# Two transformer layers on one core: order of loads, bias rows, squares and splits ahead of the first feed-forward block

## The edit

The small loads (`rel` and `selector`, each twice, for partitions 0 to 32 and 64 to 96) and `x` are issued ahead of the modulation's slots. The bias rows are computed for pairs of heads, one on partitions 0 to 32 and one on 64 to 96, and ScalarE's copies stand between its squares. The sums of squares move from VectorE to GpSimd. VectorE works six slots, then the reciprocal, then two slots, without waiting for the broadcast. The first block is split in halves, the second one in quarters by ScalarE and GpSimd during the modulated norm. TensorE has 12 warming matmuls after the broadcast and 15 after the second group's columns, instead of 3. The stores of the bias rows go from ScalarE's queue to SyncE's, and the loads of the later constants come after them.

```diff
@@ -176,9 +176,9 @@
         with ExitStack() as s:
-            selector = alloc(s, "selector", [33, NDIST])
-            rel = alloc(s, "rel", [33, 8])
-            relb = alloc(s, "relb", [33, 8, P])
+            selector = alloc(s, "selector", [97, NDIST])
+            rel = alloc(s, "rel", [97, 8])
+            relb = alloc(s, "relb", [97, 8, P])
             biasrow = [alloc(s, f"biasrow{h}", [P, NDIST]) for h in range(8)]
@@ -469,20 +470,31 @@
 
-            sp.wait_ge(rel_in, 16)
-            sp.wait_ge(sel_in, 16)
-            for b in range(4):
-                load_first(b)
+            for u in range(2):
+                sp.dma_start(rel[64 * u:64 * u + 32, :], ten["rel"]).then_inc(rel_in, 16)
+            sp.dma_start(selector[64:97, :], ten["selector"]).then_inc(sel_in, 16)
             sp.dma_start(x[:], ten["x"]).then_inc(x_in, 16)
-            for b in range(4, ADA_FIRST):
+            load_first(0)
+            load_first(1)
+            sp.dma_start(ident, ten["consts"][:, 0:P]).then_inc(ident_in, 16)
+            for b in range(2, ADA_FIRST):
                 load_first(b)
             load(0, 0)
             load(0, 1)
+            sp.wait_ge(brow_copied, 8)
+            for h in range(8):
+                sp.dma_start(scratch[h], biasrow[h][:]).then_inc(brow_out, 16)
+            next_load(1, 0)
+            next_ada(ADA_FIRST, 0)
+            next_ada(ADA_FIRST + 1, 1)
+            next_load(1, 1)
+            next_ada(ADA_FIRST + 2, 0)
             sp.dma_start(consts[:, P:], ten["consts"][:, P:]).then_inc(consts_in, 16)
-            next_ada(ADA_FIRST, 0)
+            for e, name in enumerate(("w2k", "w2v")):
+                sp.dma_start(w2[:, e], ten[name].rearrange("(i p) n -> p i n", p=P)).then_inc(w2_in, 16)
 
             late = (ADA_BLOCKS - ADA_FIRST) // 2
-            with sp.Fori(1, late) as p:
+            with sp.Fori(2, late) as p:
                 for k in range(2):
@@ -833,19 +845,33 @@
 
-            pe.wait_ge(sel_in, 16)
+            pe.wait_ge(sel_in, 32)
             pe.wait_ge(relb_ready, 1)
-            for h in range(8):
-                if h >= 2:
-                    pe.wait_ge(brow_copied, h - 1)
-                k = 2 * (h % 2)
-                mm(ps[:, k, :], relb[:, h, :], selector[:, 0:S])
-                mm(ps[:, k + 1, 0:NDIST - S], relb[:, h, :],
-                   selector[:, S:NDIST]).then_inc(brow_sum, 1)
+            for pair in range(4):
+                if pair >= 2:
+                    pe.wait_ge(brow_copied, 2 * pair - 2)
+                k = 4 * (pair % 2)
+                for first, end in ((0, S), (S, NDIST)):
+                    for u in range(2):
+                        rows = slice(64 * u, 64 * u + 33)
+                        last = mm(ps[:, k + 2 * u + first // S, 0:end - first],
+                                  relb[rows, 2 * pair + u, :], selector[rows, first:end])
+                last.then_inc(brow_sum, 1)
+            pe.wait_ge(brow_copied, 8)
+            begin_stats()
+            pe.wait_ge(sq_ready, DT)
+            add_columns(square[0])
+            add_columns(square[1], stop=True).then_inc(ms_ready, 1)
+            ada_columns(0)
             pe.wait_ge(ident_in, 16)
-            stats()
-            for g in range(2):
-                ada_columns(g)
+            pe.wait_ge(rinv_ready, 1)
+            for i in range(NT):
+                last = mm(ps[:, 5, i * P:i * P + P], rinv[:, i:i + 1].to_broadcast([P, P]), ident)
+            last.then_inc(rstd_ready, 1)
+            norms[0] += 1
+            keep_warm(4 * WARM)
+            ada_columns(1)
+            keep_warm(5 * WARM)
             ffn(0, AT["ffn1"], 0)
@@ -1148,9 +1174,11 @@
 
-            def prenorm(shift=None, first=0, end=DT):
+            def prenorm(shift=None, first=0, end=DT, after=None):
 
                 for t in range(first, end):
+                    if after is not None and t:
+                        after(t - 1)
                     act.wait_ge(normed_ready, count["normed"] + 1)
...
@@ -1255,31 +1291,46 @@
 
-            act.dma_start(selector[:], ten["selector"]).then_inc(sel_in, 16)
-            act.dma_start(rel[0:32, :], ten["rel"]).then_inc(rel_in, 16)
             act.dma_start(cols[:], ten["cols"]).then_inc(cols_in, 16)
-            act.dma_start(ident, ten["consts"][:, 0:P]).then_inc(ident_in, 16)
-            for e, name in enumerate(("w2k", "w2v")):
-                act.dma_start(w2[:, e], ten[name].rearrange("(i p) n -> p i n", p=P)).then_inc(w2_in, 16)
+            act.dma_start(selector[0:33, :], ten["selector"]).then_inc(sel_in, 16)
             act.wait_ge(cols_in, 16)
             fn(c_act[:], col("c", 0, DT), ACT.Silu).then_inc(c_ready, 1)
-            for h in range(8):
-                act.wait_ge(brow_sum, h + 1)
-                k = 2 * (h % 2)
-                fn(biasrow[h][:], ps[:, k:k + 2, :].rearrange("p a n -> p (a n)")[:, 0:NDIST]) \
-                    .then_inc(brow_copied, 1)
+
+            def bias_rows(pair):
+                act.wait_ge(brow_sum, pair + 1)
+                for u in range(2):
+                    k = 4 * (pair % 2) + 2 * u
+                    fn(biasrow[2 * pair + u][:], ps[:, k:k + 2, :].rearrange("p a n -> p (a n)")[:, 0:NDIST]) \
+                        .then_inc(brow_copied, 1)
+
             act.wait_ge(x_in, 16)
-            act.wait_ge(filled, 1)
-            for t in range(DT):
+            for t in range(3):
                 squares(t, x[:, t, :])
+            bias_rows(0)
+            squares(3, x[:, 3, :])
+            bias_rows(1)
+            squares(4, x[:, 4, :])
+            bias_rows(2)
+            squares(5, x[:, 5, :])
+            bias_rows(3)
+            squares(6, x[:, 6, :])
+            squares(7, x[:, 7, :])
             take_root()
-            hi(0, 0)
-            act.wait_ge(brow_copied, 8)
-            for h in range(8):
-                act.dma_start(scratch[h], biasrow[h][:]).then_inc(brow_out, 16)
+            act.wait_ge(raw_in[0], 16)
+            for u in range(2):
+                half = slice(4 * u, 4 * u + 4)
+                fn(w_hi[0][:, half, :], raw[0][:, half, :]).then_inc(split_hi if u else first_hi, 1)
+
+            def second_hi(t):
+                if t == 0:
+                    act.wait_ge(raw_in[1], 16)
+                if t < 4:
+                    pair = slice(2 * t, 2 * t + 2)
+                    fn(w_hi[1][:, pair, :], raw[1][:, pair, :]).then_inc(split_hi if t == 3 else second_quarter, 1)
+
             act.wait_ge(mods_ready, 1)
-            prenorm(mods[:, 0:8])
-            ffn(AT["ffn1"], x)
+            prenorm(mods[:, 0:8], after=second_hi)
+            ffn(AT["ffn1"], x, second_split=True)
 
@@ -1513,6 +1564,21 @@
         def _(pool):
+            for t in range(1, DT - 2):
+                pool.wait_ge(sq_ready, t + 1)
+                if t > 1:
+                    pool.wait_ge(sumsq_step, t - 1)
+                nc.gpsimd.tensor_tensor(sumsq[:], sumsq[:], square[t % 2][:], ALU.add).then_inc(sumsq_step, 1)
+            for t in range(4):
+                pool.wait_ge(split_hi if t == 3 else second_quarter, 2 if t == 3 else t + 1)
+                pair = slice(2 * t, 2 * t + 2)
+                if t == 3:
+                    pool.wait_ge(split_lo, 1)
+                ins = nc.gpsimd.tensor_tensor(w_lo[1][:, pair, :], raw[1][:, pair, :],
+                                              w_hi[1][:, pair, :].bitcast(F32), ALU.subtract)
+                if t == 3:
+                    ins.then_inc(split_lo, 1)
+
             def sum_square(t):
@@ -1609,7 +1675,7 @@
 
-            def prenorm(gain, shift=None):
+            def prenorm(gain, shift=None, begin=None):
 
@@ -1624,7 +1690,10 @@
                 for t in range(DT):
-                    if t >= 2:
+                    if begin is not None and t == 1:
+                        begin()
+                        low(0)
+                    if t >= 2 and (begin is None or t > 2):
                         low(t - 2)
@@ -1714,22 +1783,17 @@
             def ada_start(g):
-                if g in (2, 3):
+                if g < 4:
                     dve.wait_ge(ada_sum, g - 1)
-                elif g >= 4:
+                else:
                     dve.wait_ge(ada_folded, g - 3)
                 v.memset(ada_acc[g % 2][:], 0.0).then_inc(ada_zero, 1)
-                dve.wait_ge(ada_zero, g + 1)
+                dve.wait_ge(ada_zero, g - 1)
 
             def ada_block(g, i, k):
 
                 slot = ada_raw[k]
-                if g < 2:
-                    b = 4 * g + 2 * i + k
-                    dve.wait_ge(ada_first_in[b], 16)
-                    slot = ada_slots[b]
-                else:
-                    dve.wait_ge(ada_in[k], 16 * (2 * g + i - 3))
+                dve.wait_ge(ada_in[k], 16 * (2 * g + i - 3))
                 for u in range(2):
@@ -1737,6 +1801,31 @@
                                            op0=ALU.mult, op1=ALU.add).then_inc(ada_step, 1)
+
```

(107 more changed lines are left out.)

## The computation

```python
def first_block(x, c, w_ada, b_ada, g_ffn1, w1_gu, w1_down, ...):
    c_act = jax.nn.silu(c)
    for l in range(DEPTH):
        mods = jnp.split(c_act @ w_ada[l] + b_ada[l], N_MOD, axis=-1)
        sh1, sc1, gt1, sh2, sc2, gt2, sh3, sc3, gt3 = mods
        h = modulate(rms_norm(x, g_ffn1[l]), sh1, sc1)      # h * (1 + scale) + shift
        x = x + 0.5 * gt1[:, None, :] * swiglu(h, w1_gu[l], w1_down[l])
        ...                                                  # mixer, second swiglu, final norm

def head_bias(dist):                                         # used by the second block's sparse attention
    return rel_bias[:, rel_bucket(dist)].reshape(HKV, G, *dist.shape)
```

## Where the time went without the edit

| | |
|---|---|
| time, median of 3 | 2228.83 us |
| profiled execution, its own time | 2229.58 us |
| its span | 2227.8 us |
| mean granted TensorE clock | 0.977 |
| TensorE matmul busy | 2158.5 us (97%) |
| VectorE busy | 1159.8 us (52%) |
| ScalarE busy | 738.0 us (33%) |
| GpSimd busy | 22.7 us (1%) |
| DMA | 234.99 MB, mean 105 GB/s; first fortieth of the span 357 GB/s |

### One profiled run, no edit

How to read it: one execution, slowest core, us unless ns; L and a number is a source line. 1 busy time by engine, 2 the same in 40 slices (tenths; PEclk the granted TensorE clock), 3 DMA queues, 4 the chain that set the end, 5 groups by cost and what they waited for, 6 DMA issues and landing times.

```text
span 2227.8 us, 27596 instructions
## 1 busy us (share of the span) xinstructions
PE 2158.5 (97%) x10810; PEld 1760.2 (79%) x10810; DVE 1159.8 (52%) x1865; ACT 738.0 (33%) x1086; POOL 22.7 (1%) x17
## 2 busy tenths in 40 slices
PE   7999999999999999999999999998999999999997
PEld 5888888788887778788888888775688888888886
DVE  7766665644326765533333477675555444333335
ACT  3421212312323662331211244565433434212122
POOL 0000000000000000000000000000040000000000
PEclk9999999999999999999999999999989989999998
DMA  8555553222222112222222324210223112222221
GB/s 357 189 190 187 189 189 118 98 95 104 94 96 76 39 58 95 76 94 94 94 94 94 105 87 144 83 39 20 76 95 131 39 58 76 96 93 98 99 99 63
DMA packets 35314, 234.99 MB, mean 105 GB/s; under 512 B 4347, under 2 KB 4603, under 8 KB 7708
## 3 DMA queue, kind: packets, MB, share of 16 engines
q1 hardware_dynamic: 31968, 227.62, 28.4%
q10 hardware_dynamic: 3260, 6.19, 0.8%
HBM read 229.07 MB, written 4.72 MB: 105 GB/s over the span
## 4 chain that ended last, share of the span: by engine, by line
PE 91%; DVE 5%; ACT 2%; POOL 1%; issue 1%; POOLq 0%; DMA 0%; ACTq 0%; DVEq 0%
PE ps L513 90%; PE ps L767 2%; DVE w_lo L1563 1%; ACT w_hi L1110 1%; DVE act_lo L1620 1%; POOL x L1524 0%; DVE ada_acc L1737 0%; DVE act L1629 0%; DVE normed L1629 0%; DVE x L1638 0%; DVE normed L1636 0%; POOL sumsq L1520 0%; ACT L1110 0%; ACT pt L1110 0%; ACT square L1110 0%
## 5 line engine op out<-in xcount | busy, mean ns | idle before, releaser
L513 PE MATMUL ps<-act_hi,w_hi 128*128 128x512 f32 x1816 | 720.7, 397 | 9.3 <-DVE act_lo L1620 5.6
L513 PE MATMUL ps<-act_lo,w_hi 128*128 128x512 f32 x1816 | 710.5, 391 | 0.0
L513 PE MATMUL ps<-act_hi,w_lo 128*128 128x512 f32 x1816 | 710.5, 391 | 0.0
L1110 ACT ACTIVATE w_hi<-raw 128x2048 fp32r<-128x2048 f32 (+2 forms) x201 | 340.0, 1693 | 312.8 <-PE ps L513 308.4
L1563 DVE TENSOR_TENSOR w_lo<-raw,w_hi 128x2048 fp32r<-128x2048 f32 x167 | 382.7, 2291 | 77.7 <-ACT w_hi L1110 76.0
L513 PEld LDWEIGHTS ps<-act_hi,w_hi 128*128 128x128 f32 x1816 | 343.0, 189 | 90.0 <-issue 12.8
L513 PEld LDWEIGHTS ps<-act_hi,w_lo 128*128 128x128 f32 x1816 | 342.9, 189 | 72.9
L513 PEld LDWEIGHTS ps<-act_lo,w_hi 128*128 128x128 f32 x1816 | 343.4, 189 | 70.3 <-issue 1.0
L513 PE MATMUL ps<-hid_hi,w_hi 128*128 128x512 f32 x656 | 259.9, 396 | 1.8 <-DVE hid_lo L1862 1.8
L513 PE MATMUL ps<-hid_hi,w_lo 128*128 128x512 f32 x656 | 258.9, 395 | 0.0
L513 PE MATMUL ps<-hid_lo,w_hi 128*128 128x512 f32 x656 | 258.7, 394 | 0.0
(11 more groups left out here) (324 smaller groups left out, 2042.2 us busy)
## 6 DMA issues: line engine op xcount, KB each, us to landing
raw<-in_weights SPq DMA_DIRECT2D x176, 1024.0 KB, 4.9
ada_raw<-in_ada SPq DMA_DIRECT2D x30, 1024.0 KB, 4.9
ada_slot<-in_ada SPq DMA_DIRECT2D x6, 1024.0 KB, 11.1
bias_rows<-biasrow ACTq DMA_DIRECT2D x8, 320.0 KB, 6.7
x<-in_x SPq DMA_DIRECT2D x1, 2048.0 KB, 16.3
table<-bias_rows ACTq DMA_DIRECT2D x1, 2048.0 KB, 9.2
result<-x SPq DMA_DIRECT2D x8, 256.0 KB, 2.0
consts<-in_consts SPq DMA_DIRECT2D x1, 1088.5 KB, 29.2
```

What stands on the lines that cost most here:

```text
L513: return nc.tensor.matmul(out, lhsT, rhs, start=start, stop=stop)
L1110: return nc.scalar.activation(out, in_, func, **kw)
```

## Measured

The changed kernel took 2217.16 us (median of 4 runs, 2216.86 to 2218.48) against 2228.24 us beside it (4 runs, 2225.24 to 2229.88). The profiled execution took 2218.48 us with a span of 2216.5.

A forecast was written before the change was run, and what follows sets the result against it. TensorE (97% busy) bounds the kernel. Block 0 starts near 28 + 2.1 + 6.0 + 2.1 + 7.5 = 45.7 us and ends at 56.8; block 1 follows 5.4 us earlier: 2223.4 us, range 2219.5 to 2228.5.

The forecast's parts named there:

- That only work ahead of or between TensorE's blocks can be won, and that x should come early: Opening: TensorE is 97% busy, so gains lie outside its blocks; x, landing near 9.5 us, lets squares run early.
- Six slots done on VectorE and the reciprocal at 27.5 to 28 us: Opening, VectorE: 2.66 us for a slot, slot 5 done at 27.5 us, reciprocal at 27.5 to 28 us.
- Warming matmuls at 0.25 us an instruction, 13.5 us in all: TensorE before block 0: three cost six instructions and 1.49 us, so 12 and 15 cost 6.0 and 7.5 us.
- Block 0 in 11.1 us at full clock: First feed-forward block: 12.7 us with its first 3.2 us at half speed, so 11.1 at full, ending at 56.8 us.
- That the full clock speaks for block 0: Start of block 0: the clock is then full, where it was 0.50 from 42 to 51 us before.
- Block 1 follows at once: After block 0: block 1, already split, starts at 56.8 instead of 62.2 us, 5.4 us earlier.
- The later blocks have slack on VectorE and DMA, so this stays: Behind block 1: the opening's gain of 5.4 us carries unchanged to the end, 2223.4 us.

The follow-up runs named there:

- the three variants: The changed kernel with x loaded behind four slots (2228.34 us), with GpSimd's sums cut to 8 columns (2219.4 us), or with 3 warming matmuls (2221.77 us).

## Looking back

### Why the prediction was too small

The forecast was 5.4 us, the measured gain 11.1 (interval 7.1 to 12.5), and 10.3 when it was repeated (5.8 to 11.4). Block 0 and block 1 are the first two blocks of the first feed-forward. The main cause of the measured gain is that the squares of x and the bias rows pass while VectorE works the modulation's slots, for which x has to be loaded ahead of them. With x put back behind four slots and all other edits kept, the kernel took 2228.3 us, the same as the unchanged kernel's 2227.8 beside it (ratio 1.0003, 0.9994 to 1.0012), and block 1 ended at 73.65 us (its silu, in the trace) instead of 66.58. That is 7.1 us at this point, and the lead over the kernel before is 6.8. The early load is needed for the gain; that it is enough by itself was not tried, and in the kernel before the squares started right behind the last copy of the bias rows, without a wait for x. The other 4.5 us of the traces lie behind block 1, with fewer microseconds of half clock, and their cause is open.

- **That only work ahead of or between TensorE's blocks can be won, and that x should come early:** right. x landed at 10.4 us (9.5 forecast), the slots were there from 12.9 us, and the paired bias rows overlapped: four heads in 4.64 us, where eight had taken 17.40. The Trainium skill, "TensorE: Matmul & The Clock Gate", section "The mechanism", has matmuls on different row groups overlap; the trace agrees, 1.16 us for a head instead of 2.18.
- **Six slots done on VectorE and the reciprocal at 27.5 to 28 us:** wrong by 3.2 us; the reciprocal came at 31.2. The forecast priced VectorE's multiply-adds alone, 1.33 us each, and gave GpSimd's sums no cost as they were off VectorE. The four multiply-adds that ran beside GpSimd's sums took 2.11 to 2.17 us, the others 1.28. With GpSimd's sums cut to 8 columns none took over 1.29, and the reciprocal came at 28.0. The Trainium skill, "SBUF — State Buffer", section "SBUF: two separate sides", says that a VectorE operation with two SBUF inputs and a GpSimd operation that reads SBUF exclude each other; the trace agrees with operations that took 0.9 us more.
- **Warming matmuls at 0.25 us an instruction, 13.5 us in all:** wrong; 54 instructions took 8.1 us. The price came from six instructions, 1.49 us, which started 0.21 us apart, the pace of half clock, although the windows give 1.00 there. The first 17 of the 54 had this pace too; from 36.9 us on they started 0.11 us apart. This error and that of the reciprocal go against each other: the first matmul came at 42.75 us, forecast 45.7.
- **Block 0 in 11.1 us at full clock:** wrong by 1.85; it took 12.95 us at full clock. In the trace three of VectorE's `act_lo` took 1.13 instead of 0.73 us beside GpSimd's split, and TensorE waited for `act_lo` at four of the eight tiles; no run took the split off GpSimd. Block 0's silu came at 55.70 us (56.8 forecast).
- **That the full clock speaks for block 0:** wrong. With 3 warming matmuls in place of 27 the clock was at half from before 42 to about 45 us. Block 0 took 13.1 us all the same, and block 1 ended at 65.97 us, since VectorE set the pace of block 0.
- **Block 1 follows at once:** right; it began at 55.51 us and took 11.1 us where it had taken 11.2. The opening gave 6.8 us, 1.4 more than forecast, and that it came so close is partly luck, as the errors above go against each other.
- **"The later blocks have slack on VectorE and DMA, so this stays":** the step that failed most, by 4.5 of the 5.9 us missed between the spans. The forecast carried the opening's gain to the end unchanged. Behind block 1 the same work took 2154.4 us in one trace and 2149.9 in the other, since the norms were passed at half clock in other places: the norm near 1290 us alone gave 3.2 us, and TensorE was at half clock for 80.4 us in this stretch instead of 90.3. The place of the half clock is partly chance. The kernel before alone ran from 2222.6 to 2230.1 us in 28 runs, the changed one, repeated, from 2216.6 to 2223.0, and two traces of the changed kernel have the half clock at different norms. Held up by 4.86 us at the start, it took 2220.9 to 2222.7 us in eight runs and 2226.7 to 2227.5 in four.

What stays open is whether these 4.5 us are chance alone. The two traces of the changed kernel have 2149.9 and 2150.4 us behind block 1, and all others 2152.2 to 2155.2, the one of the same kernel delayed (2153.7) among them. An estimate for the medians, each less the time at which block 1 ended in the kernel's one trace, gives 2150.2 to 2152.4 us for the changed kernel's three sets of runs (the delayed one with them) and 2152.8 to 2155.8 for the kernel before, the same delayed, and the three variants. So the moment at which a kernel reaches its norms may shift the odds. On the other side, the interval of the repeated gain, 5.8 to 11.4 us, holds the 6.8 and the 7.7 us that the opening gave in the two traces. With GpSimd's sums cut, block 1 ended 2.6 us earlier than in the changed kernel and the median was 2219.4 us, not lower; with three warming matmuls block 1 ended 0.6 us earlier and the median was 2221.8, if anything higher. So 6.8 us are shown as the change's own, and the few us beyond are not explained. A run that sets the arrival at a single norm, and nothing else, was not tried.

### What to carry to other kernels

Order the first loads by who needs them first, and by how long the chain behind them is: here the gain was gone when 2 MB of x came behind 4 of the 8 MB of weights. But clear what stands ahead of the chain as well, or the early load has nobody to use it. Price work that is moved to GpSimd also by what it does to VectorE at the same time. Don't price a long run of short matmuls by a run of six, and check a granted clock near the start of a trace against the distance at which TensorE's instructions start. In a kernel whose TensorE pauses at every norm, compare many runs, and compare the traces at a fixed point behind the change, before a difference of 0.2% in the whole is given a cause.

### What the runs showed of the hardware

- TensorE's granted clock fell from full (2.4 GHz) to half (1.2 GHz) at pauses in the norms, but not at the same ones in each execution of the same program. At the norm near 1290 us, with the same instructions, the same 16 broadcast matmuls took 3.78 us in one trace and 2.05 in another. The Trainium skill, "TensorE: Matmul & The Clock Gate", section "What's actually happening", calls the activity window free-running, not tied to the kernel's start; the two traces of one program agree.
- At the start of a trace the windows give a granted clock of 1.00 while TensorE works at the pace of half clock. Sixteen matmul instructions with one moving column took 3.55 us at 26.65 us under 1.00, 3.57 us in the kernel before under 0.50, and 1.84 us at 37.70 us. The pace doubles in the middle of a run of equal instructions, at 36.9 us in one trace of the changed kernel and at 34.5 in another. So the same 24 warming instructions took 4.52, 3.40, 4.77, 4.67 and 4.78 us in five traces, and the 30 that follow took 3.59 or 3.60 in all of them.
- VectorE and GpSimd slow each other both ways. Multiply-adds of 128x1024 took 2.11 to 2.17 us beside GpSimd's sums and 1.28 alone. GpSimd's sum of 128x512 took 1.26 us alone and up to 2.07 beside them, and with 8 columns it took 0.20 us alone and up to 1.24 beside them.
